# Transposing part of the softmax probabilities by VectorE and DMA instead of TensorE, in two attention branches of a decoder layer

## The chip, the cores and the metric

One core of a Trainium2 chip runs the whole layer in one launch. The metric is the device time of the launch in microseconds, as the median of three runs.

## The reference

The input x has 1024 tokens of 1024 channels, float32. One layer is computed: an RMSNorm, one wide input projection, three causal token mixers, three gated projections that are summed, one output projection with a residual, and a final RMSNorm.

```
h = rmsnorm(x); proj = h @ w_in            # split into q, k, v, gates of the three branches
A: 8 heads, softmax(q k^T * 64^-0.5 + (c[t] - c[s])) v,   c = cumsum of log forget gates, causal
B: 8 heads, keys and values shared; a ReLU indexer picks 256 keys per query; softmax with ALiBi over those
C: 12 heads in 3 groups, dilated sliding windows, ALiBi, groups weighted by their softmax denominators
y  = sum over branches of sigmoid(g) * ((attention * silu(z)) @ w_branch)
out = rmsnorm(x + y @ w_o)
```

In all three branches the product of probabilities and values needs the probabilities with keys on the partitions, while the softmax has queries on the partitions. So every 128x128 block of probabilities has to be transposed. This is what the change is about.

## The kernel before

A Python function, `build_plan`, writes one list of steps. Every engine (PE is TensorE, ACT is ScalarE, DVE is VectorE, POOL is GpSimd, SP is SyncE) walks this same list and issues its own instructions of each step in that order, so the list is the order of work on every engine. Semaphore waits are all that holds the engines to each other. An engine that waits holds back everything behind it in its list.

The projections are "fill": tiles of 128 output channels by 1024 tokens, each from float32 split in a high and a low part, so that a product is three matmuls (lines 1053 to 1055). A tile comes in pieces of 12 matmuls. Weights come by SP, three blocks ahead; ACT makes the high part (line 1284), DVE the low part (line 1559).

The attention of a branch runs in `pair_run` (line 220). A run is one block of 128 queries, or two short ones together, for one channel of two heads. Branches A and B have four channels each, and per channel six runs with 1+2, 3+4, 5, 6, 7 and 8 key blocks. In step s the list holds: the logits of run s (PE, line 1187; two PSUM slots of 1024 columns, one per head, when the run is wider than 512 columns), the product with the values of run s-2 ("pv", line 1220, evacuated by ACT in line 1462), the transposes of run s-1 ("turn", PE, line 1199, four blocks to a PSUM bank, copied to SBUF by ACT in line 1445, into a ring of PTS = 4 groups), and the exponentials of run s, both heads (ACT, line 1434), which read what DVE has biased (lines 1770 and 1771). Where the run before is wide, the logits of run s stand between the second and the third group of the turns (`between`). Two PSUM banks serve turns and pv in alternation. Behind that come pieces of fill, counted out by `pump`: in A 1.6 pieces for a run (3.2 for a double one), in B 1.68 (3.36). The fill in A is the next channel's q, k, v; the fill in B is the merge of A.

POOL issues the DMAs that are not weights. Values go through DRAM to be transposed: DVE transposes 32x32 squares (line 1705), POOL stores the tile (line 977), waits until it has landed, and loads it in four DMAs of pieces of 128 bytes (line 982), all at the step `v_move` at a channel's start. In the merge, POOL stores the sum of chunk c when the chunk is mixed (line 1043), waits for it, and loads chunk c+2 (line 1047). It also loads shares (line 970) and the queries of B (line 899).

Of the kernel before, what the change touches and what calls it, by code (L numbers as in the profile page):

```python
# [21 lines left out]
P = 128  # L22
D = 1024
T = 1024
KC = D // P
TB = T // P
# [15 lines left out]
COL, at = {}, 0  # L42
# [12 lines left out]
RATE_B = 0.84  # L55
PTS = 4
RELUS = 3
# [10 lines left out]
def build_plan():  # L68
# [5 lines left out]
    count = {"ring": 0, "tp": 0, "hs": 0, "S": 0, "L": 0, "unit": 0, "z": 0, "zt": 0, "qk": 0, "taken": 0}  # L74
    tiles, unit_of_tp, units_seen, last_split, last_taken = {}, [], [], {}, {}

# [142 lines left out]

    def pair_run(runs, before, rate):  # L220


        n = len(runs)
        defer[0] = True
        for s in range(n + 2):
# [18 lines left out]

            between = 1 <= s < n and runs[s - 1][0]["slots"] == 2
            if s < n and not between:
                logits()
            if s >= 2:
                pv = ring()
                for x in runs[s - 2]:  # L250
                    x["pv"] = pv
                    plan.append(("pv", x))
            if 1 <= s <= n:
                parts = [(x["b"], hh, c) for x in runs[s - 1] for hh in range(2) for c in range(x["W"] // P)]
                groups = [dict(parts=parts[g0:g0 + 4]) for g0 in range(0, len(parts), 4)]
                for x in runs[s - 1]:
                    x["groups"] = groups
                if between:
                    turn(runs[s - 1], slice(0, 2))
                    logits()  # L260
                    turn(runs[s - 1], slice(2, None))
                else:
                    turn(runs[s - 1], slice(0, None))
# [12 lines left out]
            if x["br"] == "b" and s == 0:  # L276
                next(fill[0])
                owed[0] = 0.5
            elif x["br"] == "c" and s == n:
                pick(now=False)  # L280
                pump(1)
                flush_later()
                count_now()
            elif x["br"] != "b" and s >= n:
                pump(1 if s == n else 0)
            elif x["br"] == "a" and x["ch"] == NCH["a"] - 1:
                pump(0 if x["b"] == 4 else 1)
            elif x["br"] == "c" and x["ch"] in (0, NCH["c"] - 1):
                pick(now=False)
                pump(1.25 if x["ch"] == 0 else 1.375)  # L290
                flush_later()
                count_now()
                pump(1.25 if x["ch"] == 0 else 1.375)
            elif x["br"] == "c":
                pick(now=False)
                pump(2 * rate)
                flush_later()
                count_now()
                pump(2 * rate)
            else:  # L300
                pump(many * 2 * rate)
            flush_later()
        defer[0] = False

    def attend(br, after):

        runs, before = [], {}
        for ch in range(NCH[br]):
            def next_fill(ch=ch):
                if br != "c" or ch:  # L310
                    flush()
                    fill.extend(qkv(br, ch + 1) if ch + 1 < NCH[br] else after())
                step("v_move", br=br, ch=ch, n=ch + (NCH["c"] if br == "a" else 0))
# [5 lines left out]
            before.setdefault(at, []).append(next_fill)  # L319
            if br == "a":  # L320
                for h in range(2 * ch, 2 * ch + 2) if ch else ():
                    before.setdefault(at - 5 + 2 * (h % 2), []).append(lambda h=h: step("gate_row", h=h))
            for b in range(TB):
# [4 lines left out]
                else:  # L328
                    runs.append([x])
        pair_run(runs, before, 0.8)  # L330

# [198 lines left out]
def hybrid_layer_kernel(nc, x, norm_g, w_in, b_forget, g_cq, w_uq, w_uq_idx, g_ckv, w_ukv, w_a, w_b, w_c, w_o, final_g,  # L530
# [3 lines left out]
    with ExitStack() as ctx:  # L534
# [54 lines left out]
        VT = {"c": at(48, "vtc", [P, T]), "a": at(72, "vta", [P, T])}  # L589
        v_index = {(a["br"], a["ch"]): a["n"] for kind, a in plan if kind == "v_move"}  # L590
        PR = {"a": at(28, "pa", [P, 2, T]), "b": at(32, "pb", [P, 2, T])}
        PT = {"c": at(54, "ptc", [P, 4, 4, P]), "a": at(36, "pta", [P, 4, 4, P]), "b": at(40, "ptb", [P, 4, 4, P])}

# [82 lines left out]
        cum_stored, negc_in = sem("cum_stored"), [sem(f"negc_in{i}") for i in range(4)]  # L676
        v_stored, v_in = sem("v_stored"), sem("v_in")
        v_dram = [nc.dram_tensor(f"v_scratch_{i}", [P, T], F32, kind="Internal").ap() for i in range(2)]
        stat_stored, stat_in = {g: sem(f"stat_stored{g}") for g in (1, 2)}, sem("stat_in")
# [136 lines left out]
        def turned_room(eng, grp):  # L816

            if grp["tp"] >= PTS:
                full(eng, info["unit_of_tp"][grp["tp"] - PTS]["pv"])

# [37 lines left out]
        def _(pool):  # L858
# [43 lines left out]
            for kind, a in plan:  # L902
# [58 lines left out]
                elif kind == "share":  # L961
# [11 lines left out]
                elif kind == "v_move":  # L973
# [3 lines left out]
                    pool.dma_start(mid, VT[br][:]).then_inc(v_stored, 16)  # L977
                    if ch >= 2:
                        full(pool, last_pv[br, ch - 2])
                    pool.wait_ge(v_stored, 16 * (n + 1))  # L980
                    for j in range(4):
                        pool.dma_start(V[br][ch % 2][32 * j:32 * j + 32].rearrange("a b (i c) -> a b i c", i=4),
                                       mid.rearrange("(i a) (b j c) -> j a b i c", i=4, j=4, c=32)[j]).then_inc(v_in, 16)
                elif kind == "stat_store":
                    g3 = a["g"]
# [42 lines left out]
                elif kind == "logits" and a["br"] == "b" and a["b"] in (0, 4):  # L1028

                    ch, half = a["ch"], a["b"] // 4  # L1030
                    if 0 < ch + half < NCH["b"]:
                        pool.wait_ge(slot_full, a["S"])
                        load_q(ch + half, 1 - half)
                elif kind == "w" and a["th"]:

# [4 lines left out]
                    else:  # L1040
                        pool.wait_ge(mixed, mix_base[br] + 2 * c + 2)
                    if br != "b":
                        pool.dma_start(m_dram[c], ms[:, c % 2, :]).then_inc(m_stored[c % 2], 16)  # L1043
                    if br != "c" and c + 2 < KC:
                        if br == "a":
                            pool.wait_ge(m_stored[c % 2], 16 * (KC // 2 + c // 2 + 1))
                        pool.dma_start(ms[:, c % 2, :], m_dram[c + 2]).then_inc(m_loaded[c % 2], 16)

        @block.tensor
        def _(pe):  # L1050
# [6 lines left out]
            for kind, a in plan:  # L1057
# [144 lines left out]
                elif kind == "pv":  # L1202
                    if a["col"] == 0:
                        for grp in a["groups"]:
                            freed(pe, grp["use"])
                        if a["br"] != "b":
                            pe.wait_ge(v_in, 64 * (v_index[a["br"], a["ch"]] + 1))
                        claim(pe, a["pv"])
                    out = slice(a["b"] % 2 * P, a["b"] % 2 * P + P)
                    n = a["W"] // P  # L1210
                    first = a["b"] + 1 - n
                    if a["br"] == "c" and a["ch"] // 2 == 1:
                        first = a["b"] // 2 * 2
                    at_part = {part: (grp["tp"] % PTS, j) for grp in a["groups"] for j, part in enumerate(grp["parts"])}
                    for c in range(n):
                        for hh in range(2):
                            t, j = at_part[a["b"], hh, c]
                            cols = slice(HD * hh, HD * hh + HD)
                            values = V["b"][:, c, :] if a["br"] == "b" else V[a["br"]][a["ch"] % 2][:, first + c, cols]
                            ins = pe.matmul(bank[a["pv"][0]][cols, out], values, PT[a["br"]][:, t, j, :],  # L1220
                                            start=c == 0, stop=c == n - 1)
# [38 lines left out]
        def _(act):  # L1260
# [32 lines left out]
            for kind, a in plan:  # L1293
# [119 lines left out]
                elif kind == "logits":  # L1413
                    if a["br"] == "c" and a["b"] == 0:
# [7 lines left out]
                        for hh in range(2):  # L1422
                            A(bmc[:, hh, 0:m.shape[1]], m, ACTF.Copy,
                              scale=float(np.float32(c_slope(2 * a["ch"] + hh)) * np.float32(C_GROUPS[g][1]))
                              ).then_inc(bias_ready, 1)
                elif kind == "exp":

                    if a["held"] is not None:
                        full(act, a["held"]["groups"][-1]["use"])
                    for hh in range(2):  # L1430
                        act.wait_ge(logit_ready, a["L"][hh] + 1)
# [6 lines left out]
                elif kind == "turn":  # L1438
                    u = a["unit"]
                    for grp in u["groups"][a["groups"]]:  # L1440
# [3 lines left out]
                        turned_room(act, grp)  # L1444
                        A(PT[u["br"]][:, grp["tp"] % PTS, 0:n, :].rearrange("p c q -> p (c q)"), bank[b][:, 0:n * P],  # L1445
                          ACTF.Copy).then_inc(bank_free[b], 1)
# [88 lines left out]
        def _(dve):  # L1535
# [62 lines left out]
            for kind, a in plan:  # L1598
# [90 lines left out]
                elif kind == "gate_sums":  # L1689
                    for u in a["u"]:  # L1690
                        freed(dve, u)
                    v.tensor_tensor_scan(f_cum[:], f_cum[:], f_cum[:], 0.0, ALU.add, ALU.max).then_inc(cum_ready, 1)
                elif kind in ("vc", "va"):
                    br, c, th, n = kind[1], a["c"], a["th"], v_index[kind[1], a["c"]]
# [256 lines left out]
```

## Time and profile before

| | us |
|---|---|
| runs | 1375.9, 1376.0, 1376.32 |
| median | 1376.0 |
| the profiled execution | 1376.36 |
| its span, first to last instruction | 1374.6 |

The profile is of one execution. PE is TensorE's matmuls and PEld its weight loads. A "chain" view follows the work that ended last back to its start, a "timeline" gives instructions in order of time, and "idle before" or "waited for" names what ended the idle time of an engine. The branch C attention lies at about 135 to 395 us, the merge of C up to 615 us, the attention of A from 615 to 843 us, that of B from 843 to 1096 us, then the merge of B and the output projection.

### The profile page before, as it was taken

Reading aid. Unit: us, or ns where it says so; the run is one execution under the profiler, and the core shown is the slowest. Engines: PE = TensorE matmul, PEld = TensorE weight load, DVE = VectorE, ACT = ScalarE, POOL = GpSimd, SP = SyncE. Lnnn points to the kernel's source line nnn. Section 1 sums busy time; section 2 is a strip of 40 time slices with the busy share of each in tenths; the row PEclk is TensorE's granted clock in tenths of the full one; section 3 lists DMA queues with packets and bytes.
Section 4 is the critical chain, followed back from the end, with each engine's and each line's share of the span. In section 5 each row is a group of like instructions: output and inputs, shape, how many; then the busy total and the mean of one; then the engine's idle time right before and its main releaser. Section 6 shows DMA issues by size and latency. Waiting matters only on the chain.

```text
span 1374.6 us, 20906 instructions
## 1 busy us (share of the span) xinstructions
PE 1352.1 (98%) x7882; PEld 1102.6 (80%) x7882; DVE 741.4 (54%) x1675; ACT 659.3 (48%) x1430; POOL 153.2 (11%) x259
## 2 busy tenths in 40 slices
PE   7999999999999999999999999999999999999998
PEld 6988877777878888887878777787888788888886
DVE  6568866666757874574434455533333354222634
ACT  7467766666644531115454565645454422113223
POOL 3123111102112000001101012100000030000100
PEclk9999999999999999999999999999999999999999
DMA  6055222212224322323303032211322242231522
GB/s 222 24 138 131 66 66 62 69 40 64 70 50 125 88 72 67 84 90 98 93 24 93 24 101 90 66 47 55 108 62 62 62 149 67 78 84 62 185 89 102
DMA packets 114677, 114.37 MB, mean 83 GB/s; under 512 B 10609, under 2 KB 96049, under 8 KB 114321
## 3 DMA queue, kind: packets, MB, share of 16 engines
q1 hardware_dynamic: 97824, 58.22, 15.7%
q0 software_dynamic: 16752, 54.82, 12.6%
q8 instruction: 63, 1.03, 0.3%
q14 instruction: 38, 0.30, 0.1%
HBM read 87.37 MB, written 21.45 MB: 79 GB/s over the span
## 4 chain that ended last, share of the span: by engine, by line
PE 92%; DVE 4%; ACT 2%; issue 1%; POOL 1%; DMA 0%; POOLq 0%; ACTq 0%; DVEq 0%
PE bank L1053 22%; PE bank L1055 22%; PE bank L1054 22%; PE bank L1199 6%; PE bank L1220 6%; PE slot L1187 6%; PE slot L1053 2%; PE slot L1054 2%; PE slot L1055 2%; DVE idle_out L1586 1%; PE slot L1161 1%; DVE slot L1771 1%; DVE qc L1714 1%; PE bank L1066 0%; ACT qc L1412 0%
## 5 line engine op out<-in xcount | busy, mean ns | idle before, releaser
L1053 PE MATMUL bank<-hs,w_hl 128*128 128x512 f32 x1088 | 431.8, 397 | 3.8 <-DVE qc L1714 2.9
L1055 PE MATMUL bank<-hs,w_hl 128*128 128x512 f32 x1088 | 424.3, 390 | 0.0
L1054 PE MATMUL bank<-hs,w_hl 128*128 128x512 f32 x1088 | 423.8, 390 | 0.0
L1053 PEld LDWEIGHTS bank<-hs,w_hl 128*128 128x128 f32 x1088 | 204.3, 188 | 48.9 <-issue 8.5
L1559 DVE TENSOR_TENSOR w_hl<-w_raw,w_hl 128x512 fp32r<-128x512 f32 (+1 forms) x168 | 113.5, 678 | 235.7 <-ACT w_hl L1284 234.1
L1055 PEld LDWEIGHTS bank<-hs,w_hl 128*128 128x128 f32 x1088 | 204.1, 188 | 43.6
L1054 PEld LDWEIGHTS bank<-hs,w_hl 128*128 128x128 f32 x1088 | 204.6, 188 | 39.6
L1284 ACT ACTIVATE w_hl<-w_raw 128x512 fp32r<-128x512 f32 (+1 forms) x168 | 103.9, 621 | 161.6 <-PE bank L1055 154.1
L1586 DVE TENSOR_SCALAR_CACHE_REDUCE idle_out<-score,state 128x768 uint8<-128x768 f32 (+3 forms) x140 | 115.3, 824 | 4.8
L1771 DVE CUSTOM_DVE_ANT_0 slot<-slot,score 128x128 f32<-128x128 f32 (+5 forms) x64 | 47.0, 786 | 75.4 <-PE slot L1187 75.4
L1468 ACT ACTIVATE idle_out<-score,state 128x896 bf16<-128x896 f32 x64 | 70.0, 1093 | 10.0 <-DVE state L1582 8.8
L1510 ACT ACTIVATE tm<-bank 128x512 f32<-128x512 f32 x46 | 27.5, 599 | 73.6 <-PE bank L1055 73.4
L1445 ACT ACTIVATE pta<-bank 128x512 f32<-128x512 f32 (+1 forms) x80 | 41.2, 554 | 30.7 <-PE bank L1199 30.7
L1445 ACT ACTIVATE ptb<-bank 128x512 f32<-128x512 f32 (+1 forms) x80 | 41.1, 554 | 30.7 <-PE bank L1199 30.7
L1434 ACT ACTIVATE pa<-slot,nmax 128x128 f32<-128x128 f32 (+5 forms) x64 | 47.2, 745 | 15.7 <-DVE nmax L1771 15.1
L1770 DVE TENSOR_TENSOR slot<-slot,tri_b 128x128 f32<-128x128 f32 x64 | 20.5, 320 | 63.0 <-PE slot L1187 62.4
L1434 ACT ACTIVATE pb<-slot,nmax 128x128 f32<-128x128 f32 (+5 forms) x64 | 46.9, 748 | 2.7 <-DVE nmax L1771 2.4
L1043 POOL DMA_DIRECT2D merged_scratch<-ms x16 | 9.2, 572 | 311.5 <-DVE ms L1897 165.7
L1199 PE MATMUL bank<-ident,pa 128*128 128x128 f32 x288 | 42.5, 284 | 0.7 <-ACT ya L1462 0.4
L1199 PE MATMUL bank<-ident,pb 128*128 128x128 f32 x288 | 42.5, 284 | 0.5 <-ACT yb L1462 0.3
L1749 DVE SCALAR_TENSOR_TENSOR score<-relu_t,nat,score 128x1024 f32<-128x1024 f32 (+5 forms) x42 | 37.9, 945 | 4.9 <-ACT relu_t L1397 4.4
L1434 ACT ACTIVATE share_b<-slot,c_tables 128x128 f32<-128x128 f32 (+1 forms) x96 | 38.6, 422 | 0.9 <-DVE c_tables L1771 0.8
(320 smaller groups left out, 2211.2 us busy)
## 6 DMA issues: line engine op xcount, KB each, us to landing
w_raw<-in_w_in_dram SPq DMA_DIRECT2D x136, 256.0 KB, 2.9
merged_scratch<-ms POOLq DMA_DIRECT2D x16, 512.0 KB, 3.5
ms<-merged_scratch POOLq DMA_DIRECT2D x16, 512.0 KB, 3.8
xn<-in_x_dram SPq DMA_DIRECT2D x8, 512.0 KB, 6.8
iq_st<-iq_hl POOLq DMA_DIRECT2D x32, 128.0 KB, 2.8
w_raw<-in_w_o_dram SPq DMA_DIRECT2D x16, 256.0 KB, 3.7
v_scratch<-vtc POOLq DMA_DIRECT2D x6, 512.0 KB, 3.0
vc<-v_scratch POOLq DMA_DIRECT2D x24, 128.0 KB, 3.8
```

The costliest lines, as they stand in the source:

```text
L1053: pe.matmul(out_, wh, mh, start=start, stop=False)
L1054: pe.matmul(out_, wh, ml, start=False, stop=False)
L1055: return pe.matmul(out_, wl, mh, start=False, stop=stop)
L1187: ins = pe.matmul(slot_of(a, hh)[1][:, c0:c1], qt[qp][rows, tq], kt[kp][rows, first + c0:first + c1], start=n == 0, stop=n == 2)
L1199: ins = pe.transpose(bank[grp["use"][0]][:, j * P:(j + 1) * P], PR[u["br"]][:, row, at_col:at_col + P], ident[:])
L1220: ins = pe.matmul(bank[a["pv"][0]][cols, out], values, PT[a["br"]][:, t, j, :], start=c == 0, stop=c == n - 1)
L1284: A(dst, src, ACTF.Copy).then_inc(w_high, 1)
L1434: ins = A(PR[x["br"]][:, hh, x["col"]:x["col"] + x["W"]], slot_of(x, hh)[1], ACTF.Exp, bias=mx, scale=-1.0, accum_out=dn)
L1445: A(PT[u["br"]][:, grp["tp"] % PTS, 0:n, :].rearrange("p c q -> p (c q)"), bank[b][:, 0:n * P], ACTF.Copy).then_inc(bank_free[b], 1)
L1468: A(idle_out[:, 0:W], score_of(j + 2), ACTF.Sign, bias=cand[:, j:j + 1].bitcast(F32), scale=-1.0, accum_out=val[:, j:j + 1]).then_inc(act_ ...
L1559: v.tensor_tensor(lo, src, hi.bitcast(F32), ALU.subtract).then_inc(w_low, 1)
L1586: return v.tensor_scalar(idle_out8[:, 0:W] if W <= 6 * P else idle_out[:, 0:W], score_of(j + 2), cand[:, j:j + 1].bitcast(F32), None, op, ...
```

## The change

For most runs of A and all runs of B, part of the first head's blocks is no longer transposed on PE. In A these are all first-head blocks (up to eight) of the runs of channels 0 to 2 but for the last run of channel 2, 17 runs; in B the first four of each of the 24 runs.

A new step "square" stands in the list right after the logits of run s (after the pv that is due, unless the run before is still turned in two parts). In it ACT computes the first head's exponentials (once the store of the square before has landed), DVE transposes the 32x32 squares of the moved blocks in place, and POOL stores them to a DRAM buffer (two in turn), waits for the pv that last read the target, waits for its own store, and loads the blocks back in four DMAs of 128-byte pieces with the squares in their transposed places. The target is one of two buffers in A and one single buffer in B. The later "exp" step does the second head alone. pv of such a run in A comes three steps after its logits instead of two (LAG); in B it stays at two. The turns, now sorted by head, hold only the blocks that are left, and `between` holds only where more than eight are left. The ring of turned groups is 3 in B. In B's two last steps three pieces of fill are issued instead of 1.68. The values' move is split: the store at the channel's start, the load behind the first square. The sums' transfers in the merge of A move: chunk c-1 is stored at the first half of chunk c, and chunk c+1 loaded at its second half.

```
+SQUARED = {"a": 8, "b": 4}
+LAG = {"a": 3, "b": 2}
+PTS = {"c": 4, "a": 4, "b": 3}
...
+        by_dma = [br == "b" and br in SQUARED or br == "a" and r[0]["ch"] + 1 < NCH["a"] and runs[s + 1][0]["ch"] + 1 < NCH["a"]
+                  for s, r in enumerate(runs)]
...
-            between = 1 <= s < n and runs[s - 1][0]["slots"] == 2
+            between = 1 <= s < n and runs[s - 1][0]["slots"] == 2 and open_parts(s - 1) > 8
...
-            if s >= 2:
+            due = [r for r in range(max(s - 3, 0), min(s, n)) if r + (LAG[br] if by_dma[r] and by_dma[r + 1] else 2) == s]
...
+                own = [(x["b"], 0, c) for x in runs[s] for c in range(x["W"] // P)]
+                at = len(squares) - (2 if br == "a" else 1)
+                for x in runs[s]:
+                    x.update(square=len(squares), single=sum(y["slots"] == 1 for y in squares),
+                             moved={part: k for k, part in enumerate(own[:SQUARED[br]])})
+                step("square", unit=runs[s][-1], n=len(squares), before=squares[at] if at >= 0 else None)
...
-                pump(many * 2 * rate)
+                pump(3 if s >= n else many * 2 * rate)
...
 POOL
+                elif kind == "square":
+                    pool.wait_ge(squared, n + 1)
+                    if n >= 2:
+                        pool.wait_ge(square_in, 64 * (n - 1))
+                    pool.dma_start(mid[0:W // P].rearrange("b p c -> p b c"),
+                                   PR[br][:, 0, 0:W].rearrange("p (b c) -> p b c", c=P)).then_inc(square_stored, 16)
+                    if a["before"] is not None:
+                        full(pool, a["before"]["pv"])
+                    pool.wait_ge(square_stored, 16 * (n + 1))
+                    for j in range(4):
+                        pool.dma_start(PTQ[br][n % 2][32 * j:32 * j + 32, 0:W // P, :].rearrange("a b (i c) -> a (b i) c", i=4),
+                                       mid[0:W // P, :, 32 * j:32 * j + 32].rearrange("b (i a) c -> a (b i) c", i=4)
+                                       ).then_inc(square_in, 16)
...
+                elif kind == "w" and a["br"] == "a":
+                    c = a["c"]
+                    if a["th"] == 0 and c:
+                        pool.wait_ge(mixed, mix_base["a"] + 2 * c)
+                        pool.dma_start(m_dram[c - 1], ms[:, (c - 1) % 2, :]).then_inc(m_stored[(c - 1) % 2], 16)
+                    elif c and c + 1 < KC:
+                        pool.wait_ge(m_stored[(c - 1) % 2], 16 * (KC // 2 + (c - 1) // 2 + 1))
+                        pool.dma_start(ms[:, (c - 1) % 2, :], m_dram[c + 1]).then_inc(m_loaded[(c - 1) % 2], 16)
...
 PE, pv
+                        if a["dma"]:
+                            pe.wait_ge(square_in, 64 * (a["square"] + 1))
...
 ACT
+                elif kind == "square":
+                    if a["n"]:
+                        act.wait_ge(square_stored, 16 * a["n"])
...
+                        ins = A(PR[x["br"]][:, 0, x["col"]:x["col"] + x["W"]], slot_of(x, 0)[1], ACTF.Exp, bias=mx,
+                                scale=-1.0, accum_out=dn)
...
 DVE
+                    v.transpose(PR[u["br"]][:, 0, 0:W], PR[u["br"]][:, 0, 0:W]).then_inc(squared, 1)
```

## Rows read from the trace of the kernel before

**Rows 1.** The page, part 1: busy us, share of the span, instructions.

```profile
PE 1352.1 (98%) x7882; PEld 1102.6 (80%) x7882; DVE 741.4 (54%) x1675; ACT 659.3 (48%) x1430; POOL 153.2 (11%) x259
```

**Rows 2.** Engines by stretch: A and B attention; last columns granted clock, DMA share, GB/s.

```profile
615.00:843.00 228.00, 226.01 (x1702) 180.75 (x1700) 99.87 (x240) 119.02 (x271) 25.04 (x33) 1.00 0.24 71
843.00:1096.00 253.00, 252.45 (x1818) 203.28 (x1816) 104.16 (x213) 131.56 (x297) 19.06 (x36) 1.00 0.24 71
```

**Rows 3.** Waits of PE, whole span: us in total, times, longest.

```profile
PE bank L1220 <- ACT pta L1445: 1.1, 1, 1.1
```

**Rows 4.** Chain of waits: its shares by line (whole span); pieces (start, us, what).

```profile
PE bank L1053 22%; PE bank L1055 22%; PE bank L1054 22%; PE bank L1199 6%; PE bank L1220 6%; PE slot L1187 6%; PE slot L1053 2%; PE slot L1054 2%; PE slot L1055 2%; DVE idle_out L1586 1%; PE slot L1161 1%; DVE slot L1771 1%; DVE qc L1714 1%; PE bank L1066 0%; ACT qc L1412 0%
...
646.89 1.14 PE bank L1199 x8
...
649.29 0.37 PE bank L1199 x2
...
652.40 1.24 PE bank L1220 x20
653.64 1.03 PE bank L1199 x8
...
656.10 0.59 PE bank L1199 x4
```

**Rows 5.** Groups of instructions by line: busy us, mean ns.

```profile
L1705 DVE STREAM_TRANSPOSE vta<-bank 128x512 f32<-128x512 f32 x8 | 5.7, 717 | 5.4 <-PE bank L1055 5.3
L1445 ACT ACTIVATE pta<-bank 128x512 f32<-128x512 f32 (+1 forms) x80 | 41.2, 554 | 30.7 <-PE bank L1199 30.7
```

**Rows 6.** Timeline of ACT, 652 to 653 us: the end of a run's exponentials.

```profile
652.77 0.19 ACT L1434 ACTIVATION_READ_ACCUMULATOR pa<-slot,nmax 128x1 f32 x1
```

**Rows 7.** Timeline of POOL: start, us, instructions.

```profile
173.32 0.57 POOL L977 DMA_DIRECT2D v_scratch<-vtc  x1 [27.27 <-DVE vtc L1705]
176.54 3.92 POOL L982 DMA_DIRECT2D vc<-v_scratch  x4 [2.64 <-DMA v_scratch<-vtc]
...
846.74 3.14 POOL L970 DMA_DIRECT2D share_b<-share_scratch_a  x6 [1.79 <-DMA share_scratch_a<-share_rows_a]
...
964.63 0.53 POOL L1047 DMA_DIRECT2D ms<-merged_scratch  x1 [2.64 <-DMA merged_scratch<-ms]
```

**Rows 8.** DMAs: count, KB each, median us to landing; last, line 982's least, median, most.

```profile
v_scratch<-vtc POOLq DMA_DIRECT2D x6, 512.0 KB, 3.0
...
share_b<-share_scratch_a POOLq DMA_DIRECT2D x16, 128.0 KB, 2.8
...
DMA to landing us min/median/max: 3.0/3.7/5.5
```

**Rows 9.** Timeline of PE in B: pv of neighbouring runs.

```profile
857.59 0.88 PE L1220 MATMUL bank<-ptb,vb 128*64 128x128 f32 x12
...
876.91 1.31 PE L1220 MATMUL bank<-ptb,vb 128*64 128x128 f32 x20
884.47 0.77 PE L1220 MATMUL bank<-ptb,vb 128*64 128x128 f32 x10
...
922.89 0.88 PE L1220 MATMUL bank<-ptb,vb 128*64 128x128 f32 x12
929.59 1.75 PE L1220 MATMUL bank<-ptb,vb 128*64 128x128 f32 x28
939.50 1.31 PE L1220 MATMUL bank<-ptb,vb 128*64 128x128 f32 x20
...
1004.28 1.31 PE L1220 MATMUL bank<-ptb,vb 128*64 128x128 f32 x20
1011.33 1.53 PE L1220 MATMUL bank<-ptb,vb 128*64 128x128 f32 x24
...
1076.15 1.53 PE L1220 MATMUL bank<-ptb,vb 128*64 128x128 f32 x24
1083.81 1.75 PE L1220 MATMUL bank<-ptb,vb 128*64 128x128 f32 x28
```

More of the change, by code:

```diff
@@ L55 @@
 RATE_B = 0.84
-PTS = 4
+SQUARED = {"a": 8, "b": 4}
+LAG = {"a": 3, "b": 2}
+PTS = {"c": 4, "a": 4, "b": 3}
 RELUS = 3
@@ L74, in build_plan @@
     count = {"ring": 0, "tp": 0, "hs": 0, "S": 0, "L": 0, "unit": 0, "z": 0, "zt": 0, "qk": 0, "taken": 0}
-    tiles, unit_of_tp, units_seen, last_split, last_taken = {}, [], [], {}, {}
+    tiles, unit_of_tp, units_seen, last_split, last_taken, squares = {}, [], [], {}, {}, []
     def use(b):
@@ L218, in count_now, with pair_run, open_parts @@
             counting.pop(0)()
-    def pair_run(runs, before, rate):
+    def pair_run(runs, before, rate, behind_square={}):
         n = len(runs)
+        br = runs[0][0]["br"]
+        by_dma = [br == "b" and br in SQUARED or br == "a" and r[0]["ch"] + 1 < NCH["a"] and runs[s + 1][0]["ch"] + 1 < NCH["a"]
+                  for s, r in enumerate(runs)]
+        by_dma.append(False)
+        for run, dma in zip(runs, by_dma):
+            for x in run:
+                x.update(dma=dma, moved={})
+        def open_parts(r):
+            own = sum(x["W"] // P for x in runs[r])
+            return 2 * own - len(runs[r][0]["moved"]) if by_dma[r] else 16
         defer[0] = True
@@ L260, in pair_run @@
                     logits()
+                    square()
                     turn(runs[s - 1], slice(2, None))
@@ L305, in attend @@
     def attend(br, after):
-        runs, before = [], {}
+        runs, before, behind_square = [], {}, {}
         for ch in range(NCH[br]):
@@ L329, in attend @@
                     runs.append([x])
-        pair_run(runs, before, 0.8)
+        pair_run(runs, before, 0.8, behind_square)
     def qkv(br, ch, parts=1):
@@ L1425, in _ @@
                               ).then_inc(bias_ready, 1)
+                elif kind == "square":
+                    u = a["unit"]
+                    if a["n"]:
+                        act.wait_ge(square_stored, 16 * a["n"])
+                    if u["held"] is not None and any(part[1] == 0 for part in u["held"]["groups"][0]["parts"]):
+                        full(act, u["held"]["groups"][0]["use"])
+                    act.wait_ge(logit_ready, u["L"][0] + 1)
+                    for x in u["run"]:
+                        mx, dn = stats_of(x, 0)
+                        ins = A(PR[x["br"]][:, 0, x["col"]:x["col"] + x["W"]], slot_of(x, 0)[1], ACTF.Exp, bias=mx,
+                                scale=-1.0, accum_out=dn)
+                    ins.then_inc(slot_free if u["slots"] == 2 else single_exp, 1)
                 elif kind == "exp":
@@ L1429, in _ @@
                         full(act, a["held"]["groups"][-1]["use"])
-                    for hh in range(2):
+                        if a["held"]["dma"] and not a["dma"]:
+                            act.wait_ge(square_stored, 16 * (a["held"]["square"] + 1))
+                    for hh in range(1 if a["dma"] else 0, 2):
                         act.wait_ge(logit_ready, a["L"][hh] + 1)
@@ L1692, in _ @@
                     v.tensor_tensor_scan(f_cum[:], f_cum[:], f_cum[:], 0.0, ALU.add, ALU.max).then_inc(cum_ready, 1)
+                elif kind == "square":
+                    u = a["unit"]
+                    W = len(u["moved"]) * P
+                    if u["slots"] == 2:
+                        dve.wait_ge(slot_free, u["S"] + 1)
+                    else:
+                        dve.wait_ge(single_exp, u["single"] + 1)
+                    v.transpose(PR[u["br"]][:, 0, 0:W], PR[u["br"]][:, 0, 0:W]).then_inc(squared, 1)
                 elif kind in ("vc", "va"):
```

53 lines of the change are left out of this document (39 added, 14 removed).

## The prediction

> **What bounds the kernel now.** I read the page's engine shares first: PE is busy 98% of the span and no other engine over 54%, beside weight loads that overlap PE [rows 1]. Then the two stages that change, in the table by stretch: 226.0 of 228 us and 252.5 of 253 us of PE are busy, the granted clock is 1.00, that is 2.4 GHz, and DVE and ACT are busy for about half [rows 2]. Then PE's own waits: the longest in these stages is one of 1.1 us [rows 3]. So a microsecond of PE work removed here is a microsecond gained, as long as nothing makes PE wait, and none of the work put on ACT, DVE, POOL or the DMAs costs anything by its length. The questions are how much PE work goes, and which new wait ends later than PE's own work.
>
> **What is removed.** Blocks per channel of A, first head: 3, 7, 5, 6, 7, 8, so 36; three channels less the last run (8) are 100. In B 3 and five times 4 are 23 per channel, 92 in all. Together 192 of the 576 transposes of A and B. One transpose: pieces of 2, 4 and 8 last 0.37, 0.59 and 1.03 us [rows 4], so 0.11 each: (1.03 - 0.59) / 4 and (0.59 - 0.37) / 2. The piece of 8 that follows a pv is longer where its second group must wait for ACT to empty the pv's bank (1.14) [rows 4]; that wait stays with the second group, so I don't count it as saved. 192 x 0.11 = 21.1 us. Bounds: 0.105 each, which is the slope with its rows rounded against it, 20.2; and 0.115, 6% of the span for all 716 transposes (288, 288 and 140) in the chain's shares by line [rows 4], which counts those waits in, up to 0.125 with the rounding, 24.0.
>
> **What is added beside PE.** DVE transposes 192 blocks of 128 columns at 717 ns per 512 columns [rows 5]: 34 us more, beside 204 us of DVE work in 481 us [rows 2], hidden. (Before, the source is PSUM; from SBUF it may be half as long or a little longer; the spare 277 us hide either.) DVE now also waits in its list for ACT's first exponential, about 1 us; behind it are the weights' low parts, made three blocks ahead, and the tiles' low parts, which PE asks for a piece later. Without that cover 41 waits of 1 us would eat the gain twice over. ACT loses copies: 20 groups per channel become 11 in A (16 stay 16 blocks for the one run left, so 25 fewer in all) and 14 in B (24 fewer), 49 x 0.55 = 27 us less [rows 5]. POOL issues a store and four loads for 41 squares; a step has 228 / 24 = 9.5 us in A, the issues take 3.5 to 5 us. The exponentials are the same number, only earlier for head one.
>
> **A.** A square's way: store 0.57 us of issue, landed after 3.0, then four loads, 3.92 us of issue together, each landed 3.7 us after its own issue [rows 7, 8]; the values' move of the same size and the same 128-byte pieces shows it whole. Loads wait for a pv one step after the square and are needed two steps after that pv, some 19 us later against 8, so PE doesn't wait for them. ACT waits for the store of the square before: the loads hold POOL for 4 us of each step, so the store lands some 8 us behind that step's pv, about when the next step's first exponential could begin; after a step with one piece of fill ACT comes 1 to 2 us late. That has cover where the next step has two or three pieces. One place lacks it: the two copies of turned groups now stand between a run's exponentials. Before, these end 3.7 us after the logits (649.29 to 652.96) [rows 4, 6] (652.77 + 0.19); with two copies of 0.55 in between 4.8. The next logits need both slots and come after one pv of 12 (0.8, as 20 take 1.24), five turned blocks (0.7) and one piece (652.40 - 649.66 = 2.7, and 0.2 at its ends): 4.4 to 4.5 [rows 4]. So 0.3 us per channel, three times; I take 1, bounds 0 and 2. The load of channel 3's values now stands behind 1.75 MB for B in POOL's queue, 10.5 us if each 512 KB takes the 3.0 of a store [rows 8]; they run beside the values' own way of some 11 us, and the first pv that needs it is two steps off: 0.5, bounds 0 and 3.
>
> **B.** Here the target is a single buffer, so the loads of run s can start only when pv of run s-1 is done, and must have landed by the next pv. That gap is the tightest thing in the change. From the end of one pv to the start of the next it is 884.47 - 878.22 = 6.2, 929.59 - 923.77 = 5.8, 1011.33 - 1005.59 = 5.7 and 1083.81 - 1077.68 = 6.1 where the step has few pieces of fill; a fifth, of 5.8, is as the second, two channels later [rows 9]. Of the 23 gaps the other eighteen are at least 8.2, as 931.34 to 939.50 [rows 9]. Each loses four transposes, 0.4: 5.8, 5.4, 5.3, 5.7, 5.4. The loads: POOL wakes 0.2 us after what it waits for (173.32 + 3.0 to 176.54) [rows 7, 8]. The issue of a load of half the bytes isn't in the trace: 0.98 for one twice as large, 0.52 for one with long pieces (3.14 / 6) [rows 7]; I take the middle, 0.75, as half the pieces are there. Landing: 2.8 to 3.7 [rows 8], taken as 3.1. So 0.2 + 3 x 0.75 + 3.1 = 5.55, bounds 0.2 + 1.56 + 2.8 = 4.6 and 0.2 + 2.94 + 3.7 = 6.8. Against the five gaps that is 0.6 us of waiting, bounds 0 and 6.4. In the last two steps three pieces make the gap over 10 us.
>
> The first run: its store stands behind six share loads on POOL, to 849.9 [rows 7]; with 3.0 + 0.2 for the store and 0.6 per load, as it has three blocks, its loads land at 849.9 + 0.6 + 3.2 + 1.8 + 3.1 = 858.6, its pv could start at 857.3 (857.59 less three transposes) [rows 9]: 1.3, bounds 0 and 3. The queries' loads now queue behind a square's loads, so ACT, in order, comes to them up to 2 us too early at three channel starts: 0.5, bounds 0 and 2. The sums: POOL no longer waits for DVE to finish a chunk, only for its own store, 2.6 us [rows 7], when both halves fall in one step; that shifts the next square's store, 1.0, bounds 0 and 3. Shares are late by up to a step, but are asked for three uses ahead.
>
> **Sum.** 21.1 - (1.0 + 0.5 + 0.6 + 1.3 + 0.5 + 1.0) = 16.2. The profiled execution took 1376.36 (its span and 1.8 us around it, which nothing here touches), so 1360.2; it lies 0.36 above the median of 1376.0, so 1360 to the microsecond.
>
> **A rule against it.** The Trainium skill, on the page SBUF — State Buffer, section SBUF: two separate sides, says that DMAs issued from POOL can't get their descriptors written while DVE holds the shared port in a two-port mode, as float32 copies within SBUF do, and the new transposes are float32 within SBUF. No row here has such a transpose. If each held up the loads of its step for its whole length, 0.7 us in B [rows 5], the way would be 6.25 and the five waits 3.7 us instead of 0.6, the time 1363, an estimate by that page.
>
> **Rivals.**
> 1. The short gaps are not covered and the other waits too come near their upper bounds: 6.4 + 3 + 3 + 2 + 2 of waiting, 16 of 21 us given back, 1371. For it: the largest landing of such loads is 5.5 [rows 8], so queues do form. Against it: the DMAs are busy for 0.24 of these stages [rows 2].
> 2. Slower: in B every step waits for its square. The mechanism is the single buffer: at a way of 8.6 us (0.2 + 2.94 + 5.5, the slowest landing seen [rows 8]) the five short gaps lose 15 us, and twelve of the eighteen others, 7.8 to 8.5 after the change, 6. With the 4 us elsewhere that is 25 to 26 against 21: 1381. It decides at a way of about 8.3. For it: stores, loads, sums and queries share POOL's queue, and the squares add 12.6 MB each way. Against it: this needs the slowest landing each time. The Trainium skill, on the page DMA: Bandwidth & Descriptors, section Rules for kernel authors, warns that a transpose by a rearranged pattern in a plain DMA is 19 times slower than the chip's own DMA transpose; by it this rival would be the likely one. The row of the values' move, with the same pieces, disagrees: 3.7 us a load [rows 8].
> 3. ACT becomes late: the first head's exponential waits at the head of ACT's list for a store, and behind it tile evacuations that PE's fill needs. If every one of the 41 squares cost PE 0.3 us, that is 12 us in place of the 1.5 I have for ACT, and 1371. Against it: a fill tile leaves ACT a piece, 2.7 us, per bank [rows 4], and ACT is half idle [rows 2].
> 4. Better than forecast: waits of the pv's bank go too, no new ones come: 1376.0 - 24.0 = 1352.
>
> That the transposes stay is excluded by the plan: pv takes moved blocks from the new buffers, and the turns leave them out.
>
> **Chances.** Forecast (1356 to 1367) 0.62, rival 1 0.15, rival 2 0.11, rival 3 0.08, rival 4 0.04. Measurement can tell 0.2%, 2.8 us: rival 1 is faster in 0.11, within 0.2% in 0.03 and slower in 0.01; rival 3 faster in 0.06, within in 0.02. So faster 0.83, same 0.05, slower 0.12. The range: 1354 leaves out most of rival 4, 1374 takes in rival 1 but for its end; outside lie rival 2 and these ends, about 0.17.
>
> **What would show it.** Right: 192 fewer instructions of PE; transposes' busy time in A and B down by a third; PE's waits by the squares' loads under 5 us in total, at the runs of 7 or 3+4 blocks in B and at B's first pv; none in A. Wrong: a wait of PE at most pvs of B (rival 2), PE waiting for slots or for tiles' banks behind ACT (rival 3), or loads that land later than 4 us after issue as a rule (1 or 2).

## The result, and the profile after

The changed kernel takes 1369.31 us (median of 4 runs, 1368.47 to 1370.07) against 1376.03 (1375.9 to 1376.32) before: a ratio of 0.9949, 95% interval 0.9937 to 0.9961. That is 6.7 us faster, inside the predicted range and of the predicted sign, but 9 us above the forecast of 1360: less than half of the 16 us that were forecast.

The profiled execution after has a span of 1368.3 us. First the page's engines, then the two stages by stretch (columns as in [rows 2]: length, then busy us and instructions of PE, PEld, DVE, ACT and POOL, then granted clock, DMA share, GB/s).

```profile
PE 1331.6 (97%) x7690; PEld 1084.3 (79%) x7690; DVE 771.8 (56%) x1716; ACT 627.7 (46%) x1381; POOL 297.3 (22%) x464
```

```profile
615.00:843.00 228.00, 218.71 (x1639) 174.06 (x1639) 116.90 (x268) 105.93 (x257) 90.77 (x122) 1.00 0.46 132
843.00:1096.00 253.00, 245.64 (x1719) 196.79 (x1718) 121.05 (x233) 114.12 (x262) 97.51 (x153) 0.99 0.40 116
```

Against [rows 1, 2]: 192 fewer instructions of PE, as forecast, and 20.5 us less of its work. That this is near the 21.1 forecast is chance: in experiment 5, where nothing makes PE wait, PE is busy 1327.6 us, 24.5 less than before, and some 2.7 us of what is missing here are work at half the clock (at B's start, below). And PE, which stood idle for 2.0 and 0.5 us of these two stretches, now stands idle for 9.3 and 7.4. Some 14 us of the work taken away came back as waiting. PE's own waits after (us in total, times, longest) say for what; before, the line of [rows 3] was the longest in these stages, and no other came to 0.5.

```profile
PE slot L1254 <- ACT pa L1521: 2.9, 4, 0.9
PE bank L1293 <- DMA ptsb<-square_scratch: 2.9, 4, 1.0
...
PE bank L1266 <- ACT yb L1549: 2.8, 1, 2.8
PE bank L1293 <- DMA ptsa<-square_scratch: 2.7, 1, 2.7
PE bank L1120 <- DVE qa L1809: 1.2, 2, 0.7
PE bank L1293 <- issue: 1.2, 1, 1.2
...
PE slot L1254 <- ACT pa L1508: 0.6, 1, 0.6
```

L1254 is the logits, L1293 pv, L1266 the turns, L1508 ACT's first exponential (of the squares), L1521 its second. Two of these lines were looked for, the loads in B (ptsb) and, as a sign of error, in A (ptsa). The others name ACT. So the next view is what ACT itself waited for, and in it two lines that have no counterpart before:

```profile
ACT pa L1508 <- DMA square_scratch<-pa: 27.7, 11, 3.9
ACT pb L1508 <- DMA square_scratch<-pb: 11.3, 3, 6.3
```

11 times in A and 3 times in B the first exponential stood at the head of ACT's list until the store of the square before had landed. Three places follow from stores that land late. (The 2.9 us for the loads in B are another matter, told further down.)

**A's slots.** Five times the logits wait for a slot, at 665.95, 706.33, 716.72, 762.69 and 772.82. POOL, ACT and PE around the third (start, us, engine, line, what, and in brackets the idle time before it and its releaser):

```profile
704.27 2.73 POOL L1038 DMA_DIRECT2D ptsa<-square_scratch  x4 [3.85 <-DMA square_scratch<-pa]
706.99 0.58 POOL L1068 DMA_DIRECT2D negc_rows<-cum_scratch  x1
707.56 0.84 POOL L1032 DMA_DIRECT2D square_scratch<-pa  x1
714.34 2.91 POOL L1038 DMA_DIRECT2D ptsa<-square_scratch  x4 [5.94 <-DMA square_scratch<-pa]
```

```profile
713.82 1.01 ACT L1508 ACTIVATE pa<-slot,nmax 128x896 f32<-128x896 f32 x1 [3.87 <-DMA square_scratch<-pa]
...
715.56 1.02 ACT L1521 ACTIVATE pa<-slot,nmax 128x896 f32<-128x896 f32 x1
```

```profile
716.72 1.66 PE L1254 MATMUL slot<-ka,qa 64*128 64x512 f32 x12 [0.79 <-ACT pa L1521]
```

POOL waits for its own store, then issues that square's four loads, then a gate row, and only then the next store, though DVE was through with that square at 705.8. The store lands 6.2 us after its issue (707.56 to 713.8). By the trace's landing times the four loads had landed by 708.8; the gate row, a transfer of 512 KB right ahead of the store in the queue, landed at 712.0. ACT waits 3.87 us for the store, the second exponential ends 716.6, and the logits, which need both slots, come 0.79 late. Two pieces of fill stood before these logits (24 matmuls from 710.20 to 715.93), and they were not enough. Of the five places three come after one piece of fill and two, this one and 772.82, after two.

**A's end.** Steps are short there, two pvs fall together, and the second needs the last square, whose loads POOL issued only when its store had landed:

```profile
773.33 0.98 POOL L1032 DMA_DIRECT2D square_scratch<-pa  x1
777.93 3.00 POOL L1038 DMA_DIRECT2D ptsa<-square_scratch  x4 [3.62 <-DMA square_scratch<-pa]
```

```profile
783.57 0.29 PE L1293 MATMUL bank<-ptsa,va 128*64 128x128 f32 x1 [2.73 <-DMA ptsa<-square_scratch]
```

**B's start.** Here the store stands behind six share loads:

```profile
841.97 3.13 POOL L1010 DMA_DIRECT2D share_b<-share_scratch_a  x6 [1.89 <-DMA share_scratch_a<-share_rows_a]
845.09 0.79 POOL L1032 DMA_DIRECT2D square_scratch<-pb  x1
849.69 2.48 POOL L1038 DMA_DIRECT2D ptsb<-square_scratch  x4 [3.82 <-DMA square_scratch<-pb]
```

```profile
849.13 0.58 ACT L1508 ACTIVATE pb<-slot,nmax 128x384 f32<-128x384 f32 x1 [6.28 <-DMA square_scratch<-pb]
...
854.69 0.63 ACT L1586 ACTIVATE yah<-tm 128x512 fp32r<-128x512 f32 x1 [2.08 <-DVE tm L1955]
...
857.55 0.37 ACT L1549 ACTIVATE yb<-bank 128x256 f32<-128x256 f32 x1
```

```profile
850.50 0.71 DVE L1787 STREAM_TRANSPOSE pb<-pb 128x512 f32<-128x512 f32 x1 [4.13 <-ACT pb L1508]
...
853.24 0.68 DVE L1949 TENSOR_TENSOR tm<-tm,ya 128x512 f32<-128x512 f32 x1
```

```profile
853.69 0.29 PE L1293 MATMUL bank<-ptsb,vb 128*64 128x128 f32 x1 [1.20 <-issue]
...
857.97 1.11 PE L1266 MATMUL bank<-ident,pb 128*128 128x128 f32 x4 [2.82 <-ACT yb L1549]
859.02 2.18 PE L1254 MATMUL slot<-khb,qb 64*128 64x512 f32 x12
861.13 0.69 PE L1266 MATMUL bank<-ident,pb 128*128 128x128 f32 x2
861.47 0.78 PE L1120 MATMUL bank<-hs,w_hl 128*128 128x512 f32 x1
```

Read it downwards: the store lands at 849.1 (the profile names no releaser for the first pv, but the last of its loads lands at 853.6), so ACT's exponential of the second run is 4 us late; DVE's transpose waits for that exponential, and behind the transpose in its list, and behind a weight's low part that needs ACT again, wait the merge's tile sums (L1949); ACT's next work is the high part of those tiles (yah), and behind that, in its own list, stands the evacuation of the first pv; its bank is what the next turns need. One late store passes from ACT to DVE, back to ACT, and to PE. Then PE, having stood still for most of 852 to 858, runs at half the clock until about 864 (columns as above):

```profile
856.00:858.00 2.00, 0.03 (x1) 0.03 (x1) 1.91 (x4) 1.99 (x5) 2.00 (x4) 0.76 0.25 66
858.00:862.00 4.00, 4.00 (x19) 3.21 (x20) 1.23 (x2) 1.00 (x2) 2.71 (x6) 0.50 0.80 220
862.00:864.00 2.00, 2.00 (x6) 1.56 (x5) 1.75 (x6) 1.65 (x4) 0.00 (x0) 0.53 0.49 150
```

A clock of 0.50 is 1.2 GHz. The starts of PE's timeline give the price of this place: the first pv 1.3 late, the turns behind it 2.8 of waiting, and the turns, the logits and six matmuls of fill 2.7 longer at the low clock than the same pieces before; 6.8 us in all.

### The profile page after: what moved, and what is told of

It reads as the page before. It is cut to its first block, busy times and chain, and to the rows that moved or that the text cites. A ratio compares the mean times of both kernels' runs of the same rounds, so it can differ in the third digit from the quotient of the medians.

```text
span 1368.3 us, 20758 instructions
## 1 busy us (share of the span) xinstructions
PE 1331.6 (97%) x7690; PEld 1084.3 (79%) x7690; DVE 771.8 (56%) x1716; ACT 627.7 (46%) x1381; POOL 297.3 (22%) x464
## 4 chain that ended last, share of the span: by engine, by line
PE 80%; DMA 7%; DVE 4%; POOL 4%; issue 3%; ACT 2%; POOLq 0%; ACTq 0%; DVEq 0%
PE bank L1120 20%; PE bank L1122 20%; PE bank L1121 20%; PE bank L1293 5%; DMA square_scratch<-pa 4%; PE slot L1254 4%; PE bank L1266 3%; PE slot L1120 2%; PE slot L1121 2%; PE slot L1122 2%; POOL ptsa L1038 2%; DVE idle_out L1673 1%; PE slot L1228 1%; DVE slot L1866 1%; DMA ptsb<-square_scratch 1%
## 5 line engine op out<-in xcount | busy, mean ns | idle before, releaser
L1038 POOL DMA_DIRECT2D ptsb<-square_scratch x96 | 61.8, 650 | 119.9 <-PE bank L1293 96.0
L1038 POOL DMA_DIRECT2D ptsa<-square_scratch x68 | 48.6, 721 | 77.1 <-DMA square_scratch<-pa 67.3
L1017 POOL DMA_DIRECT2D v_scratch<-vtc x6 | 3.4, 566 | 172.1 <-DVE vtc L1800 172.1
L1508 ACT ACTIVATE pb<-slot,nmax 128x128 f32<-128x128 f32 (+7 forms) x32 | 23.6, 740 | 35.6 <-DVE nmax L1866 22.8
L1521 ACT ACTIVATE share_b<-slot,c_tables 128x128 f32<-128x128 f32 (+1 forms) x96 | 38.5, 421 | 0.9 <-DVE c_tables L1866 0.8
L1866 DVE CUSTOM_DVE_ANT_0 slot<-slot,bmc 128x128 f32<-128x128 f32 (+1 forms) x96 | 30.8, 384 | 14.0 <-PE slot L1254 12.8
L1866 DVE CUSTOM_DVE_ANT_0 slot<-slot,negc 128x128 f32<-128x128 f32 (+7 forms) x48 | 36.8, 766 | 1.7
L1293 PE MATMUL bank<-pta,va 128*64 128x128 f32 x376 | 36.6, 277 | 1.1 <-ACT pta L1532 1.1
```

The source lines that it names most:

```text
L1038: pool.dma_start(PTQ[br][n % 2][32 * j:32 * j + 32, 0:W // P, :].rearrange("a b (i c) -> a (b i) c", i=4), mid[0:W // P, :, 32 * j:32 * j ...
L1293: ins = pe.matmul(bank[a["pv"][0]][cols, out], values, turned, start=c == 0, stop=c == n - 1)
L1866: v.tensor_tensor_reduce(o, o, logit_bias(x, hh), -slope, 0.0, ALU.add, ALU.min, stats_of(x, hh)[0]).then_inc(logit_ready, 1)
```

## The experiments

All are changes to the changed kernel, and each time is a median with its ratio to the kernel before and the 95% interval of that.

**1. Squares in A alone.**

```
-        by_dma = [br == "b" and br in SQUARED or br == "a" and ...
+        by_dma = [br == "a" and ...
-PTS = {"c": 4, "a": 4, "b": 3}
+PTS = {"c": 4, "a": 4, "b": 4}
```

> The changed kernel without squares in B (the ring of turned groups there back at 4; all else as changed). By the two traces A's part gives 5.1 us and B's only 1.4, because waits ate the rest. If so: 1376.0 - 5.1 = 1370.9, 1.5 above the changed kernel, and B's first pv, T and clock as before. The rival, that A's part gives nearly the 10 forecast and the squares of B cost time, gives 1366; the other rival, that B's part carries the gain, gives 1374.

Measured: 1372.39 (1370.96 to 1373.17), ratio 0.9971 (0.9961 to 0.9982). That lies between the first theory's 1370.9 and the last rival's 1374. A's part is worth 3.8 us and B's the other 3, each far below the 11 and 10 us of transposes that it takes away at 0.11. PE's waits on ACT's slots (3.1 us) and on the last load of A (2.3) are there as in the change, so they are A's own. Behind the wait for that last load the clock is at 0.50 from 783 to 786 in this profile, in the change's at 1.00, so the split between A and B is good to a microsecond or two.

**2. B's first run not moved.**

```
-        by_dma = [br == "b" and br in SQUARED or br == "a" and ...
+        by_dma = [br == "b" and s > 0 or br == "a" and ...
```

> The changed kernel, but the first run of each B channel 0 (the very first run of B) keeps its transposes on TensorE: three fewer blocks moved. Theory: the 6.8 us lost at B's start all come from that run's store, which stands behind six share loads on POOL and holds ACT's next first exponential, and with it DVE's transposes, the merge's tiles and the evacuation of the first pv; 2.7 of them are the granted clock at 0.50 after PE's stop. Then 1369.3 - 6.8 + 0.4 = 1363. Rival: the second run's square takes its place (same queue, same waits one step later), gain 0 to 2, 1367 to 1369.

Measured: 1364.36 (1363.16 to 1365.26), ratio 0.9914 (0.9900 to 0.9927): 4.9 us faster than the change, though three more blocks stay on PE. Of the 2.8 us that the turns waited for ACT's yb, 0.3 are left, and the granted clock stays at 1.00 throughout 843 to 862. The rival, that the second run's square takes the first one's place, falls. The full 6.8 did not come. In this profile the last moved pv of A starts 0.1 us earlier than in the change's (783.46 against 783.57) and ends 1.3 later, because the clock stands at 0.50 behind the wait at A's end, where the change's profile has 1.00 (columns as above, this run and then the change):

```profile
783.00:786.00 3.00, 2.54 (x24) 2.57 (x26) 0.00 (x0) 0.00 (x0) 0.94 (x2) 0.50 0.17 67
```

```profile
783.00:786.00 3.00, 2.43 (x35) 2.27 (x36) 0.00 (x0) 0.33 (x2) 0.81 (x2) 1.00 0.22 85
```

Whether the executions that were not profiled had this, of either kernel, is not shown.

**3. In A, the loads of a square behind the next store.** (The edit in short, POOL's part in words.)

```
 def square():
+    if by_dma[s]: square_store()
+    if br == "a" and s and by_dma[s - 1]:
+        step("square_load", unit=runs[s - 1][-1], n=k, before=squares[k - 2] if k > 1 else None)
 POOL
-    # square: store n; wait for pv of n-2; wait for store n; four loads of n
+    # square (A): store n        square_load (A): wait for pv of n-3; four loads of n-1
+    # the loads' semaphore in two, one per target
```

> The changed kernel, but in A POOL issues the loads of square s-1 behind the store of square s, a step later, instead of waiting for its own store and loading at once (semaphore of the loads in two, one per target). Theory: the stores of A land 4 to 6 us after issue because they queue behind the four loads of the square before, and that holds ACT's first exponential, which frees a slot late: 4.1 us of slot waits, and the 2.7 at A's last double pv. Then the store lands near 3 us, ACT no longer waits, and the time is 1369.3 - 6 = 1363. Rival (the reason of the forecast): the two copies between a run's exponentials make the slots late; then only the 2.7 at A's end goes, 1366.5. Second rival: the loads, a step later, now make pv wait: 1370 or more.

Measured: 1361.88 (1361.33 to 1362.36), ratio 0.9897 (0.9882 to 0.9912): 7.4 us faster than the change. One step of A, POOL and ACT:

```profile
703.55 0.84 POOL L1037 DMA_DIRECT2D square_scratch<-pa  x1 [5.12 <-DVE pa L1795]
704.38 2.73 POOL L1046 DMA_DIRECT2D ptsa<-square_scratch  x4
```

```profile
707.21 1.00 ACT L1516 ACTIVATE pa<-slot,nmax 128x896 f32<-128x896 f32 x1
```

POOL now waits for DVE and stores at once; ACT doesn't wait. Its waits on the stores of A fall from 27.7 us to 3.8, while those of B, which weren't touched, stay:

```profile
ACT pb L1516 <- DMA square_scratch<-pb: 10.1, 3, 5.3
ACT pa L1516 <- DMA square_scratch<-pa: 3.8, 3, 1.4
```

The landing shows the rest. The view of DMAs, of the change and then of this kernel (KB each, median us from issue to landing; negc is the gate row):

```profile
negc<-cum_scratch POOLq DMA_DIRECT2D x6, 512.0 KB, 4.9
square_scratch<-pa POOLq DMA_DIRECT2D x6, 448.0 KB, 4.7
...
square_scratch<-pa POOLq DMA_DIRECT2D x3, 384.0 KB, 6.0
...
square_scratch<-pa POOLq DMA_DIRECT2D x2, 512.0 KB, 3.9
```

```profile
square_scratch<-pa POOLq DMA_DIRECT2D x6, 448.0 KB, 3.9
ptsa<-square_scratch POOLq DMA_DIRECT2D x24, 112.0 KB, 4.2
square_scratch<-pa POOLq DMA_DIRECT2D x3, 384.0 KB, 3.5
...
square_scratch<-pa POOLq DMA_DIRECT2D x2, 512.0 KB, 4.1
```

The stores of 448 and 384 KB land 0.8 and 2.5 us sooner, and the loads, now behind a store, land in 4.2 instead of 2.7. They have a step of time for it. All of PE's slot waits in A are gone, and pv waits for no load there. The two copies still stand between a run's exponentials, so the copies were not what made the slots late. The edit does two things at once, though: it takes the loads away from ahead of the store, and the gate row too, which now goes out behind the loads, some microseconds before the next store. The rows point to the gate row as the slower neighbour: in the change it stands right ahead of all three stores of 384 KB, while the two of 512 KB, with nothing but four loads right ahead of them, landed no later there (3.9) than here (4.1). No run parts the two.

**4. The sums' transfers in their old places.** (The edit undoes the part of POOL's list for the merge of A.)

> The changed kernel with the sums' transfers of A's merge where they were before. Forecast had 1.0 us for the moved ones. Theory: they cost and give nothing that PE sees, 1369.3 within 1. Rival: in the old place POOL waits for DVE's chunk ahead of a square's store, and the time goes up by 2 to 4, 1371 to 1373.

Measured: 1370.37 (1368.12 to 1371.64), ratio 0.9956 (0.9943 to 0.9968), beside 0.9949 (0.9937 to 0.9961) of the change. No difference that can be told; what it may be worth lies within a microsecond or two either way. PE's waits on the loads of B are 4.0 us here, 2.9 in the change.

**5. The transposes gone, and nothing in their place.**

```
-    turned = PTQ[a["br"]][a["square"] % 2][:, a["moved"][a["b"], hh, c], :]
+    t, j = at_part[a["b"], 1, c]
+    turned = PT[a["br"]][:, t, j, :]
     # and no transpose on DVE, no store, no loads, no waits on them
```

> The changed kernel without the squares' way: no transpose by DVE, no store, no loads and no waits on them; pv takes, for a moved block of the first head, the turned block of the second head in its place (so the first head's moved blocks are left out of the result). The order of exponentials and copies on ACT stays as changed. It measures what taking 192 transposes off PE gives by itself. Theory, from the sum of PE's segments: 25.4 us, as the waits of a second group behind pv go too: 1350.6. Rival, the forecast's 0.11 each: 21.1, 1355. If slots are late here too, by 1 us or more, the copies between a run's exponentials are a cause of their own.

Measured: 1352.12 (1352.06 to 1352.26), ratio 0.9825 (0.9811 to 0.9838): 24.0 us less than before. That is what there was to gain, and the squares' way in the change gives 17.2 of it back. No slot is late in this kernel, with ACT's order as changed; the one wait of PE that has grown by more than 0.2 us against the kernel before is that of A's q tile for DVE (0.3 to 0.7), which the change has too.

**6. Experiments 2 and 3 together.**

> Both together: in A the loads of square s-1 behind the store of square s, and B's first run not moved. If the two causes are separate they add: 1361.9 - (1369.3 - 1364.4) = 1357. If they share a cause (all of POOL's queue a step late), the sum is less, 1360 or more.

Measured: 1355.54 (1355.44 to 1356.2), ratio 0.9849 (0.9836 to 0.9863). 7.4 and 4.9 would have made 1357.0; they add up, and 1.5 more, about what the low clock at A's end cost in experiment 2's profile (there is neither that long a stop nor a low clock in A here). No shared cause shows. This kernel beats both the one before and the change.

**7. Experiment 3, and B's first store ahead of the share loads.** Only POOL's list differs from experiment 3: logits, square (store), three share steps, the square's loads.

```
+    for kind, a in (plan[:at_b - 5] + plan[at_b - 2:at_b + 1] + shares + [("square_load", first_b)]
+                    + plan[at_b + 1:]):
```

> A's loads behind the next store, and B's first run moved as in the change, but on POOL its store stands ahead of the six share loads and its loads behind them. Theory: only the store's 3.1 us behind the share loads made ACT late at B's start, so the stop of PE, the clock at 0.50 behind it and the late first pv all go: 1361.9 - 6.8 = 1355 (2 better than without that square). Rival: the first square's loads, now behind the shares, land after 852 as before and pv waits 1 to 2: 1357. Second rival: any store makes ACT late there, as the exponential of the second run follows it by 4 us: 1360 or more.

Measured: 1356.45 (1355.44 to 1356.74), ratio 0.9855 (0.9841 to 0.9868): 5.4 us faster than experiment 3, with all blocks moved. The same three places of POOL, and ACT's second run:

```profile
834.96 0.79 POOL L1041 DMA_DIRECT2D square_scratch<-pb  x1 [2.13 <-DVE pb L1799]
835.74 3.11 POOL L1019 DMA_DIRECT2D share_b<-share_scratch_a  x6
838.84 2.50 POOL L1050 DMA_DIRECT2D ptsb<-square_scratch  x4
```

```profile
838.04 0.58 ACT L1520 ACTIVATE pb<-slot,nmax 128x384 f32<-128x384 f32 x1 [2.45 <-DVE nmax L1878]
```

The exponential comes with its logits, 845.16 is the first pv of B with no wait, and PE's clock is 1.00 all through A and B. So it was the order of two items on POOL, not the store as such. It isn't faster than experiment 6, whose interval it shares.

**8. The same, and pv multiplies PE's own turned blocks first.**

```
-    for c in range(n):
+    order = sorted(range(n), key=lambda c: (a["b"], 0, c) in a["moved"])
+    for c in order:        # the wait for the loads stands before the first moved block
```

> As the one before, and pv multiplies the blocks that PE itself has turned first and waits for the loads only then. Of the short gaps in B that hides 0.2 us per block beyond four: 0.95, 0.2, 0.96 and 0.8 of waiting should shrink by 0.4, 0.2, 0.4 and 0.2, so 1.3 us less than the one before. Rival: the waits on the loads of B have another cause than their landing (POOL's queue), and nothing changes.

Measured: 1355.21 (1354.18 to 1357.09), ratio 0.9848 (0.9835 to 0.9862). Inconclusive as to time. In its profile PE's wait for loads fell from 2.0 us (experiment 7) to 0.3, but others came up, or grew (yb was 0.3 there):

```profile
PE bank L1132 <- ACT tm L1610: 1.4, 1, 1.4
...
PE bank L1278 <- ACT yb L1562: 1.0, 1, 1.0
```

Whether these belong to the edit or vary between executions (the runs spread over 2.9 us) was not tried.

## Why the prediction was wrong

**The gross gain** was forecast at 21.1, bounds 20.2 to 24.0. Experiment 5 gives 24.0, the upper bound. The slope of 0.11 is right for a transpose in the middle of a piece, but the choice not to count the wait of a second group behind a pv was wrong: with half the first head gone many turns are of one short group, and the wait goes with it. That reason is read from the traces and was not tried by itself. Summed by PE's timeline, A's transposes fell from 37.3 to 24.4 us, 0.13 each.

**The step that failed** is the way of a store and what waits for it. In the prediction's words: "ACT waits for the store of the square before: the loads hold POOL for 4 us of each step, so the store lands some 8 us behind that step's pv, about when the next step's first exponential could begin; after a step with one piece of fill ACT comes 1 to 2 us late. That has cover where the next step has two or three pieces." The mechanism was seen; its sizes and the cover were not. A store was given the 3.0 us of an undisturbed one [rows 8]; behind the loads, and in the slowest cases the gate row, it took a median of 4.7 and 6.0. ACT waited up to 3.9 us for it. The cover failed where it was counted on: two of the five late slots come after two pieces of fill. ACT's wait for the store was given nothing, and the slots in A 1.0 us, for the two copies (bounds 0 and 2); experiment 3 gives 7.4 for the order of POOL's queue, the 2.7 at A's end included, and leaves no late slot with the copies in place. The 2.7 was excluded in words: loads "are needed two steps after that pv, some 19 us later against 8, so PE doesn't wait for them". It holds for the runs of a channel, not for the last moved run, whose pv comes a step earlier and after a step with one piece.

**B's start** was given 1.3, bounds 0 and 3, for the first pv's loads. That term by itself was right: pv waited 1.2. What was left out is who else waits for that store: ACT's next exponential, and through DVE's list and ACT's own list the first pv's bank. Experiments 2 and 7 give 4.9 and 5.4. The low clock makes 2.7 of the 6.8 in the profile.

**B's short gaps** were given 0.6, bounds 0 to 6.4. Two of the five named gaps show a wait, 0.95 (pv at 885.03) and 0.96 (at 1007.97), and 0.2 stands at a gap that wasn't named. The way was shorter than the 5.55 taken: before 885.03 POOL woke 0.4 after the end of the pv before (880.23), issued for 2.6, and pv began 1.8 later, 4.8 in all. But the gap was shorter still, 3.85 without its wait against the 5.8 that I had counted from [rows 9]. Only the four transposes were taken off it. The change also keeps the turns of such a run in one piece, so the logits, which stood between its second and third group, after the pv before, now come ahead of that pv: 1.43 us of cover gone, as PE's starts show (logits at 877.55, pv at 878.98, turns at 880.23, fill at 881.08).

**The sums** were given 1.0. One wait of PE in the change stands behind them: POOL waits 3.35 us for its own store of a sum until 1052.8, the square's store goes out behind it at 1053.88, and the pv at 1063.00 waits 0.78. But in experiment 4, with the sums in their old places, the same pv waits 0.79 and the time is the same within the noise. So moving them is not shown to cost or to save anything.

**Values and queries**, 1.0 together, left no wait of PE that the traces show.

So 24.0 less 7.4, 5.4 and some 3 leaves 8 where 6.7 came: the account closes within about 1.5 us, which I can't place. A low clock at A's end, which the change's profile doesn't have, would be of that size; whether its other executions have it is not shown. The rival that came nearest is the third, ACT late because the exponential waits for a store, 1371 at a chance of 0.08: its time is near, which is partly luck, and its chain is close to the one of B's start (there it was the evacuation of pv's bank, not a fill tile's), but it was priced as 0.3 us for each of 41 squares, where it is five slots, one pair of pvs and one start. The rule from the Trainium skill, page SBUF — State Buffer, section SBUF: two separate sides, by which POOL's descriptors starve beside DVE's copies, would have given 1363. The rows don't bear it out for these transposes: the four loads issued from 849.69 to 852.17, around the transpose at 850.50, took 0.62 each, and of all 96 in B, beside a transpose or not, none took more than 0.68 (median 0.65).

## What to carry to other kernels

When a transfer is added, list every engine that waits for its landing, then what stands behind that wait in each of their lists, and go on until the chain reaches the bounding engine; a wait on an idle engine was here worth more than the transfer's own consumer. On a queue that waits for its own store and then loads, put the next store ahead of these loads, so that nothing waits for a landing in between: that edit was worth 7.4 us, more than the whole change had gained. And take a transfer's time with what will stand in front of it in its queue, not from a row where the queue was empty.

## What the runs showed of the hardware

In the change's profile PE's clock was at 0.50 from about 857 to 864, after PE had been busy for 2.0 of the 6 us from 852 to 858, at the cost of 2.7 us; after the single stop of 2.73 us at A's end it was at 1.00. That is not the rule: in the profiles of experiments 1, 2 and 4 the stop at the same place was 2.29, 2.66 and 2.54 us long, no longer than in the change, and the clock was at 0.50 for some 3.4 us behind it, which made A's end 1.3 us later in experiment 2. DVE's transpose of 512 columns within SBUF takes 0.71 us, the same as from PSUM (0.717 [rows 5]).
